# A hybrid encoder block on eight cores: first products on half loads behind zero products, a new order of fill work, seven high-part slots and nine raw ones

**Profile.** How to read it: one execution, slowest core, us unless ns; L and a number is a source line. 1 busy time by engine, 2 the same in 40 slices (tenths; PEclk the granted TensorE clock), 3 DMA queues, 4 the chain that set the end, 5 groups by cost and what they waited for, 6 DMA issues and landing times.

```text
span 471.7 us, 6362 instructions; the slowest of 8 cores (465.7 to 471.7 us)
## 1 busy us (share of the span) xinstructions
PE 428.9 (91%) x2392; PEld 365.5 (77%) x2392; DVE 321.0 (68%) x422; ACT 257.9 (55%) x356; POOL 27.3 (6%) x60
## 2 busy tenths in 40 slices
PE   1999748999969999999999999999879999999793
PEld 0889537789758888988999888978658888889682
DVE  2737788886598565245463365456897999878795
ACT  4665546666665343132433333356758978866583
POOL 0029200000000000000000000000000000000000
PEclk9999959999989999999999999999999999999898
DMA  7999736998876110021103103769999999999931
GB/s 217 333 325 331 195 94 191 311 283 283 204 241 181 48 31 15 1 89 46 44 1 87 48 1 108 217 162 316 337 300 300 325 327 334 322 315 340 335 121 46
DMA packets 25806, 92.05 MB, mean 195 GB/s; under 512 B 2992, under 2 KB 3248, under 8 KB 25776
## 3 DMA queue, kind: packets, MB, share of 16 engines
q1 hardware_dynamic: 25776, 91.64, 62.1%
HBM read 91.11 MB, written 0.52 MB: 194 GB/s over the span
## 4 chain that ended last, share of the span: by engine, by line
PE 65%; DVE 11%; DMA 10%; ACT 5%; POOL 4%; issue 3%; SPq 1%; POOLq 0%; ACTq 0%; DVEq 0%
PE banks L1109 58%; DVE w_lo L816 6%; DMA w_raw<-in_stream_dram 5%; PE banks L1283 3%; DMA xt_tile<-in_xt_dram 3%; PE banks L1132 2%; DMA x_tile<-in_x_dram 2%; ACT w_hi L646 2%; POOL x_rstd L584 2%; PE banks L1261 1%; DVE wt_lo L816 1%; DVE v L859 1%; POOL x_root L599 1%; POOL shifted L582 1%; POOL x_sign L596 1%
## 5 line engine op out<-in xcount | busy, mean ns | idle before, releaser
L816 DVE TENSOR_TENSOR w_lo<-w_raw,w_hi 128x1024 fp32r<-128x1024 f32 x148 | 174.3, 1220 | 27.8 <-ACT w_hi L646 26.8
L646 ACT CAST w_hi<-w_raw 128x1024 fp32r<-128x1024 f32 x148 | 149.5, 1051 | 26.7 <-DMA w_raw<-in_stream_dram 14.7
L1109 PE MATMUL banks<-w_hi,h_hi 128*128 128x256 f32 (+1 forms) x304 | 92.9, 306 | 2.6 <-DVE w_lo L816 2.6
L1109 PE MATMUL banks<-w_lo,h_hi 128*128 128x256 f32 (+1 forms) x304 | 92.0, 303 | 0.0
L1109 PE MATMUL banks<-w_hi,h_lo 128*128 128x256 f32 (+1 forms) x304 | 91.9, 302 | 0.0
L1109 PEld LDWEIGHTS banks<-w_hi,h_hi 128*128 128x128 f32 x304 | 58.5, 193 | 5.3 <-issue 2.2
L1109 PEld LDWEIGHTS banks<-w_hi,h_lo 128*128 128x128 f32 x304 | 58.6, 193 | 2.2
L1109 PEld LDWEIGHTS banks<-w_lo,h_hi 128*128 128x128 f32 x304 | 58.6, 193 | 1.9
L859 DVE SCALAR_TENSOR_TENSOR v<-banks,x_rstd,v 128x256 fp32r<-128x256 f32 x32 | 14.0, 479 | 41.7 <-ACT v L678 41.5
L678 ACT ACTIVATE v<-banks,x_rstd 128x256 fp32r<-128x256 f32 x32 | 13.4, 468 | 47.6 <-PE banks L1109 47.6
L1109 PE MATMUL banks<-h_hi,w_hi 128*128 128x512 f32 x96 | 38.0, 396 | 0.0
(11 more groups left out here) (211 smaller groups left out, 722.7 us busy)
## 6 DMA issues: line engine op xcount, KB each, us to landing
w_raw<-in_stream_dram SPq DMA_DIRECT2D x148, 512.0 KB, 9.2
xt_tile<-in_xt_dram SPq DMA_DIRECT2D x8, 512.0 KB, 12.7
x_tile<-in_x_dram SPq DMA_DIRECT2D x8, 512.0 KB, 15.5
gain_mix<-in_g_mix_dram SPq DMA_DIRECT2D x1, 512.0 KB, 18.2
gate_f<-in_b_branch_gate_dram SPq DMA_DIRECT2D x1, 512.0 KB, 22.1
distance<-const_distance_dram SPq DMA_DIRECT2D x1, 512.0 KB, 10.4
gate_a<-in_b_branch_gate_dram SPq DMA_DIRECT2D x1, 512.0 KB, 13.6
x_own<-in_x_dram SPq DMA_DIRECT2D x1, 512.0 KB, 3.3
```

What stands on the lines that cost most here:

```text
L646: nc.scalar.copy(w_hi_buf[at][:], w_raw[RAW_HOME[j][0]][:]).then_inc(w_hi, 1)
L816: return nc.vector.tensor_tensor(dst, src, hi.bitcast(F32), ALU.subtract)
L1109: ins = nc.tensor.matmul(out_ap, a, b, start=first and q == 0, stop=last and q == 2)
```

**Starting point.**

- time, median of 3 runs: 473.3 us (472.59 to 475.2)
- the profiled execution: time, span of its slowest core: 473.53 us, 471.7 us
- spans of the cores; mean granted clock: 465.7 to 471.7 us; 0.977 to 0.990
- TensorE busy, weight loads beside it: 428.9 us (91%), 365.5 us
- VectorE, ScalarE, GpSimd busy: 321.0 us (68%), 257.9 us (55%), 27.3 us (6%)
- read from HBM: 91.11 MB, 194 GB/s over the span
- 360 to 408 us: TensorE 48.00 us busy, DMA share 1.01, 328 GB/s

**Task.**

```python
h = rmsnorm(x, g_mix)
u = h @ w_in                       # columns [fourier | q | k | v]
y_f = fourier_mix(u_f) @ w_fourier_out      # real 2-D DFT over positions and channels of a group
y_a = diff_attention(q, k, v, lam, slopes, g_subln, lam_init) @ w_attn_out
gates = sigmoid(h @ w_branch_gate + b_branch_gate)
merged = gates[0] * y_f + gates[1] * y_a
x = x + merged @ w_o
h2 = rmsnorm(x, g_ffn)
x = x + (silu(h2 @ w_ffn_gate) * (h2 @ w_ffn_up)) @ w_ffn_down
h3 = rmsnorm(x, g_ple)
x = x + sigmoid(h3 @ w_ple_gate) * (p @ w_ple_proj)
return rmsnorm(x, g_final)
```

**Modification.**

- 18 products of a tile of zeros stand on TensorE ahead of the first real one; VectorE sets the zeros.
- The first two key chunks and the first tile of x transposed come as halves, each with its semaphore, and are cast and subtracted by halves.
- Slots: 7 high (one more at 184 until QT 0) and 9 raw in place of 6 and 10.
- SCHEDULE: RT 0 comes ahead of PS 2; Q 1 ahead of U 0; U, UT and G are interleaved; F 0 ahead of S 0; V, T, G and A change places in attention; G 3 moves up, mT 0 down. Casts and subtractions of the first keys move behind the queries and into U; a_nat moves to Q 0 0; three of the gates' sigmoids and the slot subtractions move.
- ScalarE squares one more x tile, VectorE one less; between oT 0 and x1T 1 chunks are made at most 3 ahead of the next one used.
- The first half of the gates' bias comes later, after the first four keys, and both halves from contiguous memory.

```diff
--- before.py
+++ after.py
@@ -44,8 +44,10 @@
...
 CHUNK = 1024
-HI_SLOTS = 6
-RAW_SLOTS = 10
+HI_SLOTS = 7
+NEAR = 3
+IDLE_TURNS = 18
+RAW_SLOTS = 9
 
@@ -103,7 +105,7 @@
...
 SUMS = HALVES + 1
-SQUARES_DVE = (HALVES - 2, HALVES - 1)
+SQUARES_DVE = (HALVES - 2,)
 X_ORDER = [t for n in range(HALVES) for t in (HALVES + n, n)]
@@ -116,24 +118,24 @@
...
 
-    out = FIRST_KEYS + [("V", 0, 0), ("V", 0, 1), ("PS", 0), ("PS", 1), ("PS", 2), ("RT", 0), ("PS", 3), ("RT", 1), ("PS", 4)]
-    out += [("Q", 0, 0), ("AT", 0), ("Q", 0, 1), ("AT", 1)] + unit("U", 0) + unit("Q", 1) + [("QT", 0)]
-    out += unit("U", 1) + [("QT", 1), ("UT", 0)] + unit("G", 0) + [("UT", 1), ("V", 0, 2)] + unit("G", 1)
-    out += [("CH", 0), ("V", 0, 3), ("S", 0)] + unit("F", 0) + unit("F", 1)
+    out = FIRST_KEYS + [("V", 0, 0), ("V", 0, 1), ("PS", 0), ("PS", 1), ("RT", 0), ("PS", 2), ("RT", 1), ("PS", 3), ("PS", 4)]
+    out += [("Q", 0, 0), ("AT", 0), ("Q", 0, 1), ("AT", 1)] + unit("Q", 1) + [("QT", 0)]
+    out += [("U", 0, 0), ("QT", 1), ("U", 0, 1), ("U", 1, 0), ("U", 1, 1), ("G", 0, 0), ("UT", 0), ("G", 0, 1), ("UT", 1)] + unit("G", 1)
+    out += [("CH", 0), ("V", 0, 2)] + unit("F", 0) + [("S", 0), ("V", 0, 3)] + unit("F", 1)
     for p in range(PAIRS):
...
         if p == 0:
-            out += [("T", a, 0), ("S", b), ("T", a, 1)] + unit("G", 2)
+            out += [("T", a, 0), ("S", b), ("G", 2, 0), ("T", a, 1), ("G", 2, 1)]
         else:
-            out += [("V", p, 0), ("T", a, 0), ("S", b), ("T", a, 1), ("V", p, 1), ("V", p, 2)]
+            out += [("V", p, 0), ("T", a, 0), ("S", b), ("V", p, 1), ("T", a, 1), ("V", p, 2)]
         if p < PAIRS - 1:
...
         else:
-            out += [("oT", 0), ("V", p, 3), ("A", 0, 0), ("PV", a), ("T", b, 0), ("OS", a), ("A", 0, 1), ("ON", a),
-                    ("T", b, 1), ("A", 1, 0), ("PV", b), ("OS", b), ("G", 3, 0), ("ON", b)]
-    out += [("oT", 1), ("A", 1, 1), ("A", 0, 2), ("A", 0, 3), ("G", 3, 1), ("mT", 0), ("A", 1, 2), ("A", 1, 3)]
+            out += [("oT", 0), ("V", p, 3), ("A", 0, 0), ("A", 0, 1), ("PV", a), ("T", b, 0), ("OS", a), ("G", 3, 0),
+                    ("ON", a), ("T", b, 1), ("A", 1, 0), ("PV", b), ("OS", b), ("G", 3, 1), ("ON", b)]
+    out += [("oT", 1), ("A", 1, 1), ("A", 0, 2), ("A", 0, 3), ("A", 1, 2), ("mT", 0), ("A", 1, 3)]
     out += [("O", 0, 0), ("O", 0, 1), ("mT", 1), ("O", 1, 0), ("O", 1, 1), ("O", 0, 2), ("O", 0, 3), ("O", 1, 2)]
@@ -157,7 +159,7 @@
...
 
-MAKES_CHUNKS = {_s: _after[0][-1] != "T" and _after[0] not in ("CH", "OS", "ON")
+MAKES_CHUNKS = {_s: (_after[0][-1] != "T" or _after[0] == "RT") and _after[0] not in ("CH", "OS", "ON")
                 and _after not in MERGES and _second not in MERGES
@@ -173,7 +175,7 @@
...
 
-GATES = {("G", 1, 0): 0, ("V", 0, 3): 1, ("A", 1, 1): 2, ("G", 3, 1): 3}
+GATES = {("G", 1, 0): 0, ("V", 0, 2): 1, ("V", PAIRS - 1, 3): 2, ("A", 0, 2): 3}
 
@@ -231,27 +233,28 @@
...
 
-    free = {at: (-1 if step is None else STEP[step], event) for at, step, event in pool}
+    free = {at: (-1 if step is None else STEP[step], event) for at, step, event, _ in pool}
+    until = {at: len(SCHEDULE) if step is None else STEP[step] for at, _, _, step in pool}
     out = {}
     for j in chunks:
-        at = min(free, key=lambda a: free[a][0])
+        at = min((a for a in free if STEP[last_step(j)] < until[a]), key=lambda a: free[a][0])
         out[j] = (at, *free[at])
...
 LAST_S, LAST_V = ("S", HEADS - 1), ("V", PAIRS - 1, 3)
-HI_POOL = [(64 + 4 * r, None, None) for r in range(HI_SLOTS)]
-RAW_POOL = [(88 + 4 * r, None, None) for r in range(RAW_SLOTS)]
-RAW_POOL += [(at, LAST_S, ("score_done", 2 * HEADS)) for at in (184, 188)]
-RAW_POOL += [(at, LAST_V, ("v_done", 4 * PAIRS)) for at in (8, 12, 16, 20)]
+HI_POOL = [(64 + 4 * r, None, None, None) for r in range(HI_SLOTS)] + [(184, None, None, ("QT", 0))]
+RAW_POOL = [(92 + 4 * r, None, None, None) for r in range(RAW_SLOTS)]
+RAW_POOL += [(at, LAST_S, ("score_done", 2 * HEADS), None) for at in (184, 188)]
+RAW_POOL += [(at, LAST_V, ("v_done", 4 * PAIRS), None) for at in (8, 12, 16, 20)]
 HI_HOME = homes(HI_POOL, range(N_CHUNKS))
...
 
-    return sum(RAW_HOME[i][0] == RAW_HOME[j][0] for i in RAW_HOME if i <= j)
+    return sum(RAW_HOME[i][0] == RAW_HOME[j][0] for i in RAW_HOME if 2 <= i <= j)
 
@@ -261,6 +264,9 @@
...
         n += 1
+    if STEP["oT", 0] <= here < STEP["x1T", 1]:
+        after = next(FIRST[a] for a in SCHEDULE[here + 1:] if COUNT[a])
+        n = min(n, after + NEAR)
     return n
@@ -298,9 +304,9 @@
...
 
-        w_hi_buf = {at: place(f"w_hi{at}", at * K, [P, CHUNK], F32R) for at, _, _ in HI_POOL}
-        w_raw = {at: place(f"w_raw{at}", at * K, [P, CHUNK]) for at, _, _ in RAW_POOL}
-        w_lo_buf = {at: place(f"w_lo{at}", at * K, [P, CHUNK], F32R) for at, _, _ in RAW_POOL}
+        w_hi_buf = {at: place(f"w_hi{at}", at * K, [P, CHUNK], F32R) for at, *_ in HI_POOL}
+        w_raw = {at: place(f"w_raw{at}", at * K, [P, CHUNK]) for at, *_ in RAW_POOL}
+        w_lo_buf = {at: place(f"w_lo{at}", at * K, [P, CHUNK], F32R) for at, *_ in RAW_POOL}
 
@@ -346,6 +352,8 @@
...
         o_nat = place("o_nat", 200 * K, [P, D])
+
+        zeros = place("zeros", 200 * K, [P, HALF], F32R)
 
@@ -425,6 +433,9 @@
...
 
+        zeros_set, early_hi, early_lo = sem("zeros_set"), sem("early_hi"), sem("early_lo")
+        keys_in = [[sem(f"keys_in{c}_{n}") for n in range(2)] for c in range(2)]
+        x0_in = [sem(f"x0_in{n}") for n in range(2)]
         x_sq, x_inv = sem("x_sq"), sem("x_inv")
@@ -520,7 +531,7 @@
...
             def load_bias(n, gate):
-                sp.dma_start(gate[:], b_branch_gate[:, n * D:(n + 1) * D]).then_inc(bias_in[n], 16)
+                sp.dma_start(gate[:], b_branch_gate[n]).then_inc(bias_in[n], 16)
 
@@ -542,13 +553,20 @@
...
 
+            def load_keys(c, n):
+                sp.dma_start(w_raw[RAW_HOME[c][0]][:, half(n)], stream[STREAM_AT[c]][:, half(n)]).then_inc(keys_in[c][n], 16)
+
             sp.dma_start(cols[:], cols_in).then_inc(col_in, 16)
-            keys0, keys1, values = FIRST["K", 0, 0], FIRST["K", 1, 0], FIRST["V", 0, 0]
-            load_chunk(keys0)
-            for k in range(KT):
+            values = FIRST["V", 0, 0]
+            load_keys(0, 0)
+            for n in range(2):
+                sp.dma_start(xt_tiles[0][:, half(n)], xt[0][:, half(n)]).then_inc(x0_in[n], 16)
+            load_keys(1, 0)
+            for k in range(1, KT):
                 sp.dma_start(xt_tiles[k][:], xt[k]).then_inc(xt_in[k], 16)
-                if k == 0:
-                    load_chunk(keys1)
+                if k == 1:
+                    load_keys(0, 1)
+                    load_keys(1, 1)
             load_chunk(values)
@@ -561,11 +579,12 @@
...
             early = [(STEP["PS", SUMS - 1], load_channels), (STEP["QT", 1], load_distance), (STEP[LAST_S], load_late)]
-            for n, j in enumerate(sorted(set(RAW_HOME) - {keys0, keys1, values, values + 1})):
+            for n, j in enumerate(sorted(set(RAW_HOME) - {0, 1, values, values + 1})):
                 while early and RAW_HOME[j][1] >= early[0][0]:
...
                 load_chunk(j)
-                if n == 5:
+                if n == 9:
+                    sp.wait_ge(k_done, 4)
                     load_bias(0, gate_f)
@@ -656,9 +675,9 @@
...
                 n = SQ_AT[t]
-                ge(act, x_sq, n - 3)
+                ge(act, x_sq, n - 2)
                 act.wait_ge(x_in[t], 16)
-                square(x_tiles[t][:], x_squares[n % 4][:], x_mean[:, t:t + 1], x_sq)
+                square(x_tiles[t][:], x_squares[n % 3][:], x_mean[:, t:t + 1], x_sq)
 
@@ -689,19 +708,31 @@
...
 
-            his_until(1)
+            def early_keys_hi(c, n):
+                act.wait_ge(keys_in[c][n], 16)
+                ins = nc.scalar.copy(w_hi_buf[HI_HOME[c][0]][:, half(n)], w_raw[RAW_HOME[c][0]][:, half(n)])
+                ins.then_inc(w_hi if n else early_hi, 1)
+
+            early_keys_hi(0, 0)
             act.wait_ge(col_in, 16)
-            for k in range(KT):
+            for n in range(2):
+                act.wait_ge(x0_in[n], 16)
+                nc.scalar.activation(h_hi[:, 4 * n:4 * n + 4, 0, :], xt_tiles[0][:, half(n)].rearrange("p (t n) -> p t n", n=P),
+                                     ACT.Copy, scale=gain_col[:, 0:1]).then_inc(early_hi if n == 0 else n_hi, 1)
+            early_keys_hi(1, 0)
+            turned_hi(1)
+            early_keys_hi(0, 1)
+            early_keys_hi(1, 1)
+            made[0] = 2
+            for k in range(2, KT):
                 turned_hi(k)
-                if k == 0:
-                    his_until(2)
             his_until(4)
...
             square_x(5)
+            square_x(1)
             position_hi(0)
-            square_x(1)
             his_until(6)
@@ -709,6 +740,7 @@
...
             values_hi(("V", 0, 0))
+            square_x(3)
             his_until(8)
@@ -721,7 +753,8 @@
...
```

(66 more changed lines are left out.)

**After the run.** Run time went up by 2.7%.

The changed kernel takes 485.57 us against 473.02 us, a ratio of 1.0271 (95% interval 1.0223 to 1.0320): 2.7% slower. Its profiled execution has spans of 475.4 to 483.4 us.

A forecast was written before the change was run, and what follows sets the result against it. TensorE, busy 91% of the span, and what feeds it at its gaps set the end, with transfers binding 312 to 436 us; -8.7 + 1.6, middle even, about -7: 466.3 us, 8 times in 10 between 460 and 471.5.

The forecast's parts named there:

- one 512 KB chunk less in hand: End, 312 to 436 us, bound by transfers: one raw slot fewer costs 1.6 us back at 330 GB/s.
- The front: First stage, from TensorE's first real product at 10.14 us: 5.2 us won, returning as a wait before the last position sum.
- first twelve products 3.2 us shorter: First stage, 10.14 to 16.1 us: zero products let the real ones meet the fast clock, about 3.2 us less.
- 2 us sooner by split loads: First stage: split loads and casts let the first real products start about 2 us earlier.
- the x rows would not come sooner: Last combined x row stays at 50.19 us, so 5.2 us return as a wait ahead of the last position sum.
- The reordering of keys and queries: Second stage, 48 to 72 us: idle 3.4 and 5.1 us plus 3 us of clock, 11.5 us in all, to be filled.
- the four subtractions of keys: Second stage: the k_lo subtractions, 2.5 us on VectorE ahead of a_nat, move behind it.
- a net gain of 8.7 us over both stages: First and second stages: 11.5 + 5.2 us, less some 8 us of loss remaining, gives 8.7 us gained.
- gains there be swallowed by the transfers: Merge stage, 312 to 360 us: gains there would be swallowed by the transfers; no size given.
- The way to the other side: Nine raw slots starve 75 to 136 us and the feed-forward, plus a clock drop: 476.5 us; slower was given 0.06.

**Why the prediction was wrong.**

Forecast was 466.3 us, 1.4% faster; measured 485.57 against 473.02 us.

**The main cause.** It is the swap of slots, from six high and ten raw to seven and nine. Alone in the kernel before it costs 12.9 us (ratio 1.0270), as much as the whole change (1.0271), and taken back in the changed kernel it leaves a ratio of 1.0076. So in the changed kernel the swap is 1.9 of the 2.7 points; the rest is a loss by the new order and a limit on the fill work (below), less what the new front gains. The prediction knew the swap and priced it at one 512 KB chunk less in hand at the start of the last stretch, 1.6 us at 330 GB/s. That step failed: the term was mis-sized by a factor of eight, for two reasons that the runs separate:

- The raw slot is missing in every stretch in which the transfers run ahead, not once. The transfers stand still when no slot is free and are saturated later: with seven and nine slots alone, 11 weight chunks in place of 12 had been issued ahead of the first stand, and from 48 to 60 us 130 GB/s were moved against 206 on the median core. On that core the delay showed in two places, 4.8 us between the first attention weights and the attention output and 3.3 us in the feed-forward (the slowest core, which sets the time, had lost 3.3 us by the first attention weights already, 140.5 us against 137.2). These come short of 12.9 us, in part since the trace of the kernel before is from runs that took 2.8 us longer than those beside the slots alone. On a chip whose cores had a clock near 0.93 one raw slot fewer cost 3.5 and 4.3 us in two sets of runs.
- The high slot was priced at nothing, but cost nearly as much again: some 3.3 us on that chip, seven high and nine raw against six and nine (by two executions of the one and four of the other, which do not overlap). The likely way is that a free high slot makes ScalarE go for the cast of a chunk that hasn't landed, with other steps behind it in its list. ScalarE's waits for chunks were 20.4 us with six and nine and 28.1 with seven and nine on that chip (at full clock 14.4 us with six and ten and 27.8 with seven and nine). The Trainium skill, page "TensorE: Matmul & The Clock Gate", section on the array's architecture, calls the queues of ScalarE and VectorE strict first in, first out; by that rule the steps behind must wait, and the trace agrees: with seven and nine the query casts ran right behind late chunks at 91.7 and 98.8 us, 86.1 and 92.5 us before. But with the high slot alone they came only 1.6 us later and the first attention weights no later; the cost sat behind them, up to the attention output and in the feed-forward. That steps held up in ScalarE's list make up the 3.3 us is argued, not shown. How 12.9 us split at the full clock was not measured.

**The front: the terms were too large.** The forecast had the first twelve products 3.2 us shorter behind the zero products, and 2 us sooner by split loads. The zero products did bring the fast clock: the second four products took 1.09 us, where they took 1.91, and the fifth to the twelfth 1.6 us less together. But the first four took 2.3 us from start to start before and after, as they wait for casts; the forecast had charged that to the clock too. The Trainium skill, page "TensorE: Matmul & The Clock Gate", Part 1, says a TensorE that was idle starts at half rate; by that rule the first products run at 1.2 GHz, and their spacing in the trace before agrees (0.43 us apart against 0.23), though the column of the granted clock shows 1.00 for that stretch. The first product started 0.8 us sooner where 2 were forecast, and the first keys ended 1.6 us sooner where 5.2 were. With more, smaller loads 164 GB/s were moved in the first 12 us against 220 (178 against 211 on the median core); no run changed the loads alone. The last combined x row came 1.9 us later (52.08 against 50.19), on the median core 0.5 us. That the x rows would not come sooner, and swallow the front, was right in its direction.

**The reordering of keys and queries: right in direction, about half in size.** The prediction had the four subtractions of keys move out of the way of the Fourier branch, and a net gain of 8.7 us over both stages. With the slots put back the first attention weights turn at 131.6 us against 137.2, in runs beside which the kernel before took 2.8 us less. So a gain of some 3 to 5 us was there, and the slots took 5.3 us back in the changed kernel, all of it. The subtractions did not leave the chain that ended last: with the slots put back, too, 2.4 us of them stand in it at 78.5 us, ahead of the queries' low part.

**Merge and feed-forward: a step that was missing.** The forecast let gains there be swallowed by the transfers and looked for no loss. The merge stage took 48.4 us in place of 45.7, with the slots back too (48.6), and 45.7 again with the old fill order and without the limit. The limit (between the attention output and the end of the merge stage, chunks are made at most three ahead) was the dearer part: without it the changed kernel took 479.07 us (1.0181), since VectorE's work from 312 to 360 us (29.0 us busy against 39.5 before) had been put off into a feed-forward in which VectorE has little to spare (44.1 of 48 us busy from 360 to 408 us before, 45.4 after). The feed-forward took 106.2 us with the limit and 101.1 without. The new order of the fill work was not run by itself.

**The way to the other side** that the prediction named, nine raw slots starving 75 to 136 us and the feed-forward with a clock drop on top, is in part what happened: ScalarE's waits for chunks between 24 and 120 us rose from 2.8 to 14.1 us on the median core, the feed-forward took 106.2 us in place of 99.6, and the granted clock was 0.86 from 84 to 96 us, where it had been 1.00. It had neither the high slot nor the limit, and at 476.5 us it was 9 us too small. The chain of before showed 18.4 us of transfer at 417.6 us and saturated transfers for 120 us: this kernel already ended in a wait for transfers, and it paid for a slot more than once.

**What the change was worth without the swap.** With six and ten slots, the old fill order from attention on and no limit, the kernel took 0.9940 (0.9895 to 0.9984) of before, 479.66 us against 481.24 by the medians, at a clock near 0.93. That is the front, the new order up to the first scores and one more high slot early on, together; none of them was run alone.

**What to carry to other kernels.**

A buffer in a ring can be worth more than one transfer: it sets how far transfers run ahead in every stretch, so before taking one away, count the stretches in which the transfers stand still and are saturated right after. A second kind of buffer that lets an in-order engine start earlier is only free if its input has landed by then; otherwise everything behind it in that engine's list waits. And a limit on preparing ahead moves work, it doesn't remove it: look whether the engine is short where the work lands.

**What the runs showed of the hardware.**

The kernel before took 470.2 us on one chip and 481.2 us on another. On the second, busy stretches from about 24 to 170 us had a granted clock of 0.81, later ones 1.00. Two stretches of the run with nine raw slots, the second time:

```profile
36.00:48.00 12.00, 12.00 (x89) 11.89 (x88) 9.15 (x15) 6.19 (x12) 11.08 (x18) 0.81 1.03 345
...
216.00:264.00 48.00, 47.49 (x325) 42.73 (x324) 22.90 (x45) 15.11 (x30) 1.48 (x4) 1.00 0.07 23
```

TensorE was busy 12.00 of 12 and 47.49 of 48 us, with another mix of products in the second. The Trainium skill, "TensorE: Matmul & The Clock Gate", Part 1, tells of a limiter that takes a die to 13/16 of the clock when three of its cores run dense products; the 0.81 agrees, but here it was let go with TensorE at 47.5 of 48 us. Whether the second mix is a lighter load, no run tells. The slots alone cost 12.9 us at the full clock and 7.6 us on this chip, in keeping with a slower TensorE hiding part of the waits for transfers; no run separates that.
